# Thirteen of 26 projection tiles of a conv and banded attention layer: native fp32 products or split products

**Trace summary.** How to read it: one execution, slowest core, us unless ns; L and a number is a source line. 1 busy time by engine, 2 the same in 40 slices (tenths; PEclk the granted TensorE clock), 3 DMA queues, 4 the chain that set the end, 5 groups by cost and what they waited for, 6 DMA issues and landing times.

```text
span 3054.5 us, 63463 instructions
## 1 busy us (share of the span) xinstructions
PE 3004.9 (98%) x25230; PEld 2947.3 (96%) x25230; DVE 1950.8 (64%) x3277; ACT 1636.9 (54%) x2636; POOL 664.3 (22%) x293
## 2 busy tenths in 40 slices
PE   9999998999999999989999999999999999999999
PEld 8999998999999998869999999999999999999999
DVE  6777776655544567757777788645548865554454
ACT  6677675566788643565444434444444444444443
POOL 3333333444444432114444300000000000000000
PEclk9999999999999999989999999999999999999999
DMA  5444443445444454325555534555554455555554
GB/s 207 150 151 151 144 147 136 168 167 172 158 151 137 153 183 145 118 83 182 178 184 184 182 127 151 183 189 192 183 188 165 153 180 192 181 191 188 184 191 165
DMA packets 72432, 506.67 MB, mean 166 GB/s; under 512 B 7920, under 2 KB 10480, under 8 KB 11504
## 3 DMA queue, kind: packets, MB, share of 16 engines
q1 hardware_dynamic: 71728, 503.16, 48.1%
q10 hardware_dynamic: 576, 1.72, 0.2%
HBM read 502.75 MB, written 2.10 MB: 165 GB/s over the span
## 4 chain that ended last, share of the span: by engine, by line
PE 93%; DVE 5%; ACT 2%; issue 1%; DMA 0%; SPq 0%; DVEq 0%; ACTq 0%
PE bank L454 12%; PE bank L453 12%; PE bank L455 12%; PE bank L467 5%; PE bank L2309 4%; PE banks L2309 4%; PE bank L2310 4%; PE banks L2310 4%; PE bank L2311 4%; PE banks L2311 4%; PE banks L2085 3%; PE banks L2086 3%; PE banks L2087 3%; PE bank L2086 3%; PE bank L2085 3%; PE bank L2087 2%
## 5 line engine op out<-in xcount | busy, mean ns | idle before, releaser
L430 ACT ACTIVATE whi<-raw 128x1024 fp32r<-128x1024 f32 x896 | 937.2, 1057 | 945.9 <-PE bank L455 368.1
L437 DVE TENSOR_TENSOR wlo<-raw,whi 128x1024 fp32r<-128x1024 f32 x667 | 851.3, 1288 | 445.5 <-ACT whi L430 444.6
L437 POOL TENSOR_TENSOR wlo<-raw,whi 128x1024 fp32r<-128x1024 f32 x231 | 607.3, 2630 | 940.5 <-ACT whi L430 929.6
L453 PE MATMUL bank<-xa_hi,whi 128*128 128x272 f32 (+1 forms) x1984 | 577.3, 291 | 3.9 <-DVE wlo L437 3.8
L454 PE MATMUL bank<-xa_lo,whi 128*128 128x272 f32 (+1 forms) x1984 | 568.9, 287 | 0.0
L455 PE MATMUL bank<-xa_hi,wlo 128*128 128x272 f32 (+1 forms) x1984 | 567.9, 286 | 0.0
L453 PEld LDWEIGHTS bank<-xa_hi,whi 128*128 128x128 f32 x1984 | 374.1, 189 | 6.2 <-issue 4.6
L454 PEld LDWEIGHTS bank<-xa_lo,whi 128*128 128x128 f32 x1984 | 375.5, 189 | 1.2
L455 PEld LDWEIGHTS bank<-xa_hi,wlo 128*128 128x128 f32 x1984 | 374.1, 189 | 0.0
L453 PE MATMUL bank<-xb_hi,whi 128*128 128x256 f32 (+1 forms) x1120 | 318.3, 284 | 2.1 <-DVE wlo L437 2.1
L454 PE MATMUL bank<-xb_lo,whi 128*128 128x256 f32 (+1 forms) x1120 | 316.8, 283 | 0.0
(11 more groups left out here) (462 smaller groups left out, 6816.8 us busy)
## 6 DMA issues: line engine op xcount, KB each, us to landing
raw<-in_w SPq DMA_DIRECT2D x250, 1024.0 KB, 4.8
raw<-in_v SPq DMA_DIRECT2D x128, 1024.0 KB, 5.2
raw<-in_u SPq DMA_DIRECT2D x96, 1024.0 KB, 4.8
hT<-in_hT SPq DMA_DIRECT2D x4, 544.0 KB, 6.8
out<-hT SPq DMA_DIRECT2D x8, 256.0 KB, 2.4
raw<-in_w SPq DMA_DIRECT2D x2, 512.0 KB, 5.8
r_keys<-in_keys ACTq DMA_DIRECT2D x1, 1024.0 KB, 4.7
c_mask<-in_masks ACTq DMA_DIRECT2D x1, 320.0 KB, 2.9
```

What stands on the lines that cost most here:

```text
L430: act.activation(whi[:, (2 * t.q + half) % 4, :], raw[:, t.q, half * 1024:(half + 1) * 1024], ACT.Copy).then_inc(w_hi_done, 1)
L437: eng.tensor_tensor(wlo[:, t.q, at], raw[:, t.q, at], whi[:, slot, :].bitcast(F32), ALU.subtract).then_inc(w_lo_done[half], 1)
L453: te.matmul(ps, hi, x[0][:, kk, cols], start=(kk == 0), stop=False)
```

**Old kernel.**

| what | value |
|---|---|
| time, median of 3 runs | 3054.91 us (3054.23 to 3056.29) |
| profiled execution: time, span | 3056.34 us, 3054.5 us |
| TensorE, VectorE, ScalarE, GpSimd busy over the span | 98%, 64%, 54%, 22% |
| 1112 to 1186 us: TensorE, VectorE, GpSimd busy | 74.00, 62.40, 22.33 us of 74 |
| 1186 to 1212 us | 26.00, 17.33, 5.59 us of 26 |
| 1212 to 1240 us | 28.00, 20.36, 4.47 us of 28 |
| 1240 to 1265 us | 25.00, 19.03, 4.46 us of 25 |
| 1265 to 1285 us | 16.86, 14.96, 4.46 us of 20 |
| 1285 to 1315 us | 28.53, 17.31, 4.66 us of 30 |
| 1315 to 1366 us | 40.44, 27.57, 4.67 us of 51 |
| ScalarE's table loads, 1112 to 1366 us | 1.28 us each; of them 8 before the Exp of a root, 9 before the Ln and others |

**Computes.**

```python
xn = rms_norm_2(x, norm1_g)
proj = xn @ w_in + b_in                 # 26 tiles of 128 output columns
c0 = 2 * CONV_CH                        # 8 value tiles, 8 gate tiles
conv_in = proj[..., :c0]
q = proj[..., c0:c0 + ATTN_CH]          # 8 tiles
k = proj[..., c0 + ATTN_CH:c0 + ATTN_CH + KV_CH]
v = proj[..., c0 + ATTN_CH + KV_CH:]
conv_out = conv_group(conv_in, ...)     # a * sigmoid(gate), 31 taps, layer norm, silu
attn_out = swa_group(q, k, v, ...)      # q, k normed (per head), rotary, band of 128, softmax
mixed = jnp.concatenate([conv_out, attn_out], axis=-1)
x = x + mixed @ w_out
```

**Patch.** Thirteen tiles (gates of convs 1 to 7, k, v, q0 to q3) are made as split products of `xb`; the other thirteen stay native on `xn1`. The output projection ahead of the layer writes `xn1` and also both parts of `xb`. ScalarE rounds the thirteen weight tiles; GpSimd subtracts both halves of the gates and the second half of k, v and the q tiles, VectorE the first half of these six. `Tile.w` counts split tiles so that two of them share `whi`, and `free` names the tile whose end frees the slot. In this layer one table set that holds both Ln and Exp is loaded by hand. Some tensors move in SBUF.

```diff
+SPLIT_AT = (3, 5, 7, 8, 9, 11, 12, 14, 15, 17, 18, 20, 21)
+NATIVE = T_WOUT - T_CONV - len(SPLIT_AT)
...
+        if T_CONV <= base < T_WOUT and base - T_CONV in SPLIT_AT:
+            at = SPLIT_AT.index(base - T_CONV)
+            self.k, self.w = T_CONV + at, at % 2
+            self.free = T_CONV + SPLIT_AT[at - 2] if at > 1 else T_CONV - 1 - at
...
-        def table_for(act, function):
+        def root_tables(act):
+            act.preload_act_table_set("natural_log_exp_and_others")
...
         def split_hi(act, t):
             act.wait_ge(w_loaded[t.q], 16 * t.m + 16)
             for half in range(2):
-                need(act, halves_done, 2 * t.n + half - 3 if not static(t.n) or t.n not in RESUMED else 2 * T_CONV)
-                act.activation(whi[:, (2 * t.q + half) % 4, :], ...
+                need(act, halves_done, 2 * t.n + half - 3 if t.free is None else 2 * t.free + half + 1)
+                act.activation(whi[:, 2 * t.w + half, :], ...
-        def split_lo(eng, t, half):
+        def split_lo(eng, t, half, in_turn=False):
+            if in_turn:
+                eng.wait_ge(w_lo_done[half], t.k)
...
         # out_scalar, output projection ahead of the layer
+                        act.activation(at3(y[0], j - 1, slice(0, n)), at3(hT, j - 1, cols), ACT.Copy,
+                                       scale=par(gain, j - 1)).then_inc(x_hi_done, 1)
                         if base == T_BOUT:
-                            act.activation(at3(y, j - 1), at3(hT, j - 1, cols), ACT.Copy, scale=par(gain, j - 1))\
+                            act.activation(at3(xn1, j - 1), at3(hT, j - 1, cols), ACT.Copy, scale=par(gain, j - 1))\
                                 .then_inc(xn1_done, 1)
         # out_vector
-                    if within(j - 1, KT) and base != T_BOUT:
+                    if within(j - 1, KT):
                         ve.wait_ge(x_hi_done, SPLITS[base] + j)
                         ve.scalar_tensor_tensor(at3(y[1], j - 1, slice(0, n)), ...
...
         def swa_tensor(te, ch):
+            def project_any(t, pieces):
+                if t.free is None:
+                    project_fp32(te, t, xn1, SEQ, pieces)
+                else:
+                    project(te, t, xb, slice(0, SEQ), halves=range(pieces[0] // 8, pieces[-1] // 8 + 1))
...
         # swa_scalar
+            split_hi(act, conv_tile(1, 1))
             for k in range(IN_PRELUDE - 1):
+                if k == IN_PRELUDE - 2:
+                    split_hi(act, Tile(T_SWV, 0, 0))
                 conv_gate(act, k)
                 side_products(act, k + 1)
+                if k < IN_PRELUDE - 3:
+                    split_hi(act, conv_tile(k + 2, 1))
...
                 if s < FREE:
                     conv_gate(act, IN_PRELUDE - 1 + s)
+                    root_tables(act)
+                    if s < FREE - 1:
+                        split_hi(act, conv_tile(IN_PRELUDE + s, 1))
...
         def q_root(act, ch, j, with_conv):
-            table_for(act, ACT.Ln)
...
         # swa_vector
                 conv_evac_a(ve, k)
+                if k == IN_PRELUDE - 2:
+                    split_lo(ve, Tile(T_SWK, 0, 0), 0, in_turn=True)
...
+                if s < FREE:
+                    split_lo(ve, q_tile(s), 0, in_turn=True)
...
         def swa_pool(po, ch):
-            for k in range(CONV_T):
-                side_sum(po, k + 1)
+            def both(t):
+                split_lo(po, t, 0, in_turn=True)
+                split_lo(po, t, 1)
+            both(conv_tile(1, 1))
+            for k in range(IN_PRELUDE - 2):
+                side_sum(po, k + 1)
+                if k < IN_PRELUDE - 3:
+                    both(conv_tile(k + 2, 1))
+            split_lo(po, Tile(T_SWK, 0, 0), 1)
+            split_lo(po, Tile(T_SWV, 0, 0), 1)
+            side_sum(po, IN_PRELUDE - 1)
+            both(conv_tile(IN_PRELUDE - 1, 1))
+            split_lo(po, q_tile(0), 1)
+            for k in range(IN_PRELUDE, CONV_T):
+                side_sum(po, k)
+                both(conv_tile(k, 1))
+                split_lo(po, q_tile(k - IN_PRELUDE + 1), 1)
+            side_sum(po, CONV_T)
```

More of the change, by code:

```diff
@@ L56 @@
 TILES = T_PEERQ + 2 * PEER_HEADS + EARLY
-NATIVE = T_WOUT - T_CONV
+SPLIT_AT = (3, 5, 7, 8, 9, 11, 12, 14, 15, 17, 18, 20, 21)
+NATIVE = T_WOUT - T_CONV - len(SPLIT_AT)
 SUBKEYS = 128
@@ L204, in __init__ @@
         self.k = self.n - (NATIVE if base >= T_WOUT else 0)
+        self.w, self.free = self.q % 2, None
+        if T_CONV <= base < T_WOUT and base - T_CONV in SPLIT_AT:
+            at = SPLIT_AT.index(base - T_CONV)
+            self.k, self.w = T_CONV + at, at % 2
+            self.free = T_CONV + SPLIT_AT[at - 2] if at > 1 else T_CONV - 1 - at
+        if base == T_WOUT and static(i) and 4 * i + s < 2:
+            self.free = T_CONV + SPLIT_AT[4 * i + s - 2]
     def next(self):
         t = Tile.__new__(Tile)
-        t.k = T_CONV if static(self.n) and self.n == T_WOUT - 1 else self.k + 1
+        t.k = self.k + 1
         t.q = (self.q + 1) % 4
+        t.w, t.free = t.q % 2, None
         t.m = self.m + (self.q == 3)
@@ L242, in build @@
         hT = tensor(ctx, "hT", [P, KT, L])
-        with ExitStack() as st:
-            xn1 = tensor(st, "xn1", [P, KT, SEQ])
         xb = (tensor(ctx, "xb_hi", [P, KT, L], F32R), tensor(ctx, "xb_lo", [P, KT, L], F32R))
@@ L299, in build @@
         with ExitStack() as st:
-            (c.gr, c.ar, c.sg, c.kr, c.vr, c.v1, c.k1, c.qr, c.q1, c.qsq, c.qrn, c.qn, c.qf, c.t1,
-             c.half, c.cos, c.sin, c.rstd, c.ksq, c.krn) = (
-                tensor(st, "c_" + name, [P, SEQ]) for name in ("gr", "ar", "sg", "kr", "vr", "v1", "k1",
+            (c.gr, c.ar, c.sg, c.vr, c.v1, c.k1, c.qr, c.q1, c.qsq, c.qrn, c.qn, c.qf, c.t1,
+             c.half, c.cos, c.sin, c.rstd) = (
+                tensor(st, "c_" + name, [P, SEQ]) for name in ("gr", "ar", "sg", "vr", "v1", "k1",
                                                                "qr", "q1", "qsq", "qrn", "qn", "qf", "t1",
-                                                               "half", "cos", "sin", "rstd", "ksq", "krn"))
+                                                               "half", "cos", "sin", "rstd"))
             c.hc = tensor(st, "c_hc", [P, SEQ + TAPS - 1])
@@ L310, in build @@
             c.kf = tensor(st, "c_kf", [P, SEQ])
+            with ExitStack() as s2:
+                (c.kr, c.ksq, c.krn) = (tensor(s2, "c_" + name, [P, SEQ]) for name in ("kr", "ksq", "krn"))
             c.pr = tensor(st, "c_pr", [P, 2, MASK_S])
@@ L321, in build @@
             c.posi = tensor(st, "c_posi", [P, SEQ], I32)
+            xn1 = tensor(st, "xn1", [P, KT, SEQ])
         innermost.close()
@@ L383, in lone @@
                 eng.tensor_tensor(token[:, k:k + 1], con("one"), con("one"), ALU.add)
-        def table_for(act, function):
-            token_at[act] = (token_at[act] + 1) % 8
-            k = 8 * list(token_at).index(act) + token_at[act]
-            act.activation(token[:, k:k + 1], con("one"), function)
+        def root_tables(act):
+            act.preload_act_table_set("natural_log_exp_and_others")
         def at3(t, j, cols=slice(None)):
@@ L428, in split_hi @@
             for half in range(2):
-                need(act, halves_done, 2 * t.n + half - 3 if not static(t.n) or t.n not in RESUMED else 2 * T_CONV)
-                act.activation(whi[:, (2 * t.q + half) % 4, :], raw[:, t.q, half * 1024:(half + 1) * 1024],
+                need(act, halves_done, 2 * t.n + half - 3 if t.free is None else 2 * t.free + half + 1)
+                act.activation(whi[:, 2 * t.w + half, :], raw[:, t.q, half * 1024:(half + 1) * 1024],
                                ACT.Copy).then_inc(w_hi_done, 1)
-        def split_lo(eng, t, half):
+        def split_lo(eng, t, half, in_turn=False):
+            if in_turn:
+                eng.wait_ge(w_lo_done[half], t.k)
             eng.wait_ge(w_hi_done, 2 * t.k + half + 1)
-            slot, at = (2 * t.q + half) % 4, slice(half * 1024, (half + 1) * 1024)
+            slot, at = 2 * t.w + half, slice(half * 1024, (half + 1) * 1024)
             eng.tensor_tensor(wlo[:, t.q, at], raw[:, t.q, at], whi[:, slot, :].bitcast(F32),
@@ L448, in project @@
                     te.wait_ge(x_split, SPLITS[t.n] - (8 if half == 0 else 0))
-                slot = (2 * t.q + half) % 4
+                slot = 2 * t.w + half
                 for k in range(8):
@@ L456, in project @@
                 last.then_inc(halves_done, 1)
-        RESUMED = (T_WOUT, T_WOUT + 1)
         def project_fp32(te, t, x, n, pieces=range(KT)):
@@ L484, in out_steps @@
             return j, Tile(base, i, s)
-        OUT = ((T_AOUT, xb, cols_all, "kv_norm", xa, 1), (T_BOUT, xa, cols_q, "norm1", xn1, 3),
+        OUT = ((T_AOUT, xb, cols_all, "kv_norm", xa, 1), (T_BOUT, xa, cols_q, "norm1", xb, 3),
                (T_WOUT, xa, cols_q, "norm2", xb, 4))
```

(56 more changed lines are left out.)

**Effect.** The edit cost 1.3% of the run time.

The changed kernel takes 3095.76 us (median of 4 runs, 3093.84 to 3098.68) against 3054.95 us: a ratio of 1.0132, 95% interval 1.012 to 1.0145. It is 40.8 us slower. The profiled execution, the longest of the four, has a span of 3096.7 us, 42.2 more than the span before (3054.5). The loss arises inside the layer. It begins 1.2 us later than before (1114.00 against 1112.79 us) and ends 43.7 us later: the first `whi` of the next projection stands at 1409.24 us, and stood at 1365.54 us. After it 1.5 us come back.

A forecast was written before the change was run, and what follows sets the result against it. VectorE and GpSimd, all but excluding one another, were to make the convolution section end about 17 us later rather than 16 earlier; less 4 us from tables, about 13 us longer. Predicted 3068 us, range 3042 to 3084.

The forecast's parts named there:

- TensorE's gain: Section after the output projection: thirteen split tiles at 5.63 us in place of 6.91 us give back 16.6 us of TensorE.
- The extra work on the shared resource: Between 1120 and 1275 us, 20 GpSimd half-tile subtractions (47 us) and six on VectorE (7 us) add about 50 us.
- The two halves that the prediction took as free: Two of GpSimd's 20 half-tile subtractions, 2.36 us each, come early enough to be free.
- How much of it VectorE's idle time would absorb: From 1120 to 1275 us, 27 us idle and 7 us PSUM reads absorb part; section ends about 17 us later.
- The tables: In each late head, one table for Ln and Exp removes a 1.28 us load; some 4 us in all.
- The projection before the layer, whose extra splits should hide: Output projection: the additional activation splits hide, since VectorE idled 1.5 us a tile there.
- The way to the other side: GpSimd's subtractions fall into VectorE's idle time and PSUM reads, TensorE stays full, kernel takes about 3035 us; faster 0.22.

**Why the prediction was wrong in size, though right in sign.**

The main cause of the loss is that VectorE's work on SBUF and GpSimd's exclude one another, in a section where one conv period of VectorE (14.95 us) was already longer than TensorE's two tiles (13.8 us). The change puts 20 half-tile subtractions on GpSimd. With 20 such subtractions added to the kernel before and nothing else changed, their results unread, it took 3085.8 us against 3055.5: 30.3 of the 41 us. With copies of the weights, written by ScalarE, in the place of all low parts of the changed kernel, the layer ended 36.6 of its 43.7 late microseconds earlier, and the kernel took 3069.1 us. With all low parts moved to VectorE, which needs 1.22 us for a half where GpSimd needs 2.36, it took 3072.5 us, 23.3 us less, close to the difference of 20 halves (20 x 1.14 = 22.8 us).

Point by point:

- **TensorE's gain (16.6 us, from 6.91 us of a native tile against 5.63 of a split one).** The size of the work was right; none of it reached the end. TensorE was not busy for 40 us of the stretch from conv 0's gate to q3's rotation, and its busy time there rose from 153.6 to 158.0 us, since products that followed a pause started 0.213 us apart and not 0.117, at a granted clock of 0.50 (1190.9 to 1195.6 us, after one such pause).
- **The extra work on the shared resource (about 50 us).** Right in the main. In that stretch the change adds six own halves of VectorE (7.3 us) and some 46 us of GpSimd's 20 halves of 2.36 us; VectorE's busy time rose by 43.6 us, of which 36.3 are time in which its instructions were held up. The two halves that the prediction took as free weren't quite: they ran until 1131.55 us and held up VectorE's first conv instruction by 1.8 us.
- **How much of it VectorE's idle time would absorb: the step that failed.** The prediction counted 27 us of idle time and 7 us of PSUM reads. It said that not all of it could be used, yet its 17 us are 50 less nearly all of it. (The trace of the kernel before has 31.3 us of idle time from 1120 to 1275 us, so the right figure would have made the forecast still lower.) The stretch became 41.7 us longer, and the idle time was not used up: 29.6 us before, 27.7 after. That the early convolutions have hardly any was foreseen, and they alone grew by 20.5 us; what failed is the part behind them. There VectorE idled 26.1 us before and 25.2 after, and of some 28.5 us of new work (ten halves of GpSimd and four of VectorE) 21.2 made that part longer. Two runs say the same. With the 20 subtractions on GpSimd alone VectorE idled 31.3 us of the stretch. With all low parts in VectorE's own queue it idled 18.3 us, and 24 halves, 29.3 us of work, made the stretch only 18.2 us longer.

  Why GpSimd's halves miss the idle time is argued from the timelines: VectorE idles where it waits for TensorE (14.2 us in the changed kernel), for the root of k (4.7) or, which it never did before, for a side sum (4.5). GpSimd's halves begin when the high parts and the side sum are done; in the early convolutions that is in the middle of VectorE's taps: ten taps took 11.5 us in place of 7.3.
- **The tables (4 us).** Right: alone they bring 4.3 us. In the changed kernel the last four heads show no such gain (82.5 us against 81.7); that TensorE starts them at the lower clock would fit, and wasn't tested.
- **The projection before the layer, whose extra splits should hide.** Nearly: the layer starts 1.2 us later.
- **The way to the other side (3035 us, GpSimd in VectorE's gaps).** It didn't occur for the reason above. Even with no low part on either engine the early convolutions kept their period of 15.0 us: it was VectorE and the side sum that set it, and a faster TensorE had nothing to give there.

What stays open is how the last part divides. With both engines freed the layer still ended 7.1 us late, in spite of faster tiles and tables; ScalarE's splits ahead of the side products take part in it (VectorE waited 9.0 us for late side sums), but no run isolates them, nor TensorE's clock.

The exclusion itself is what the page "SBUF — State Buffer" of the Trainium skill describes in "SBUF: two separate sides": the port pair that VectorE and GpSimd share is an exclusive lock, held for the whole instruction; it is taken, among others, by VectorE instructions with two SBUF inputs against GpSimd instructions that read SBUF. The trace agrees: instructions on two SBUF tensors are held up for nearly GpSimd's full time (2.27 to 2.48 us each beside three halves), an eviction with one operand in PSUM between them takes 0.41 us.

**What to carry to other kernels.**

Before work goes to GpSimd because it is idle, look at what VectorE does at that moment. If its instructions read two SBUF tensors, add GpSimd's durations to VectorE's in one sum, and compare that sum, not each engine's busy share, with the bounding engine's period. Where the two take turns, the faster engine should do the work: moving the halves from the idle GpSimd to the loaded VectorE was worth 23 us. And don't subtract idle time from such a sum unless the new work is ready when the idle time comes: here 26 us of idle time shrank by 1.

**What the runs showed that was not expected.**

- The engine that comes second is recorded as busy while it waits. VectorE's taps went from 0.40 to 1.15 us each on average, and GpSimd's side sum from 4.46 us alone to 5.7 us behind taps and 8.01 us behind taps and two halves. Here a rise in busy time with the same instructions was such a wait.
- The routing stage, some 100 us behind the layer and with the same code, took 6 to 7 us more in the kernel with ScalarE's copies in place of the low parts (the low part subtraction of VectorE 1544 ns on average against 1225). The cause wasn't tested.
- A subtraction of 1024 elements on GpSimd took 4.11 us for two where both inputs and the output are one tensor, against 5.01 us for the two of the weights, each pair right after a side sum.
